# A parallel-mixer encoder block with product-key experts on one core: tile groups of 1, 2, 2 and 3, and part of the expert rows summed on TensorE

### What is the reference?

```python
h = h + mix @ w_out[l]                       # mix = gate_a * (oa @ w_branch_a) + gate_b * (ob @ w_branch_b)
h = h + peer_ffn(rmsnorm(h, g_ffn[l]), ...)  # below
return rmsnorm(h, g_final)

def one_chunk(args):                         # 128 tokens
    xk, ek, gk = args                        # ek: 8 heads x 16 experts of each token
    u = jnp.take(u_tab, ek, axis=0)
    a = jnp.einsum('cd,chkd->chk', xk, u)
    w = gk * jax.nn.gelu(a, approximate=False)
    vv = jnp.take(v_tab, ek, axis=0)
    return jnp.einsum('chk,chkd->cd', w, vv)
```

### What does the change do?

The groups become 1, 2, 2 and 3 tiles, so that five tiles are gathered (640 slots) and three are dense; the build has 96 batches of 4 tokens, not 64. Of the 640 additions of rows of the second table, 114 go to TensorE: 38, 40 and 36 of the first three tiles. ScalarE writes a diagonal matrix of the slot's weights, and two 512-column matmuls add the rows into `acc`, banks 2 and 3 of PSUM. These banks are used by attention and by the dense blocks, so such rows are added only between attentions, and VectorE adds the sum to `hcur` five times (`take_sum`). The lag between the two tables goes from 20 to 22 slots. The schedule's prices and its room are changed; it now puts 87, 88 and 137 slots in the fronts of groups 1, 2 and 3, and 328 in the dense part (19 of them in the builds). TensorE's order of work now holds the slots too.

```diff
 D = 1024
 DK = D // P
 NT = S // P
-SIZES = [1, 2, 3, 2]
+SIZES = [1, 2, 2, 3]
 GROUPS = len(SIZES)
 FIRST = [sum(SIZES[:g]) for g in range(GROUPS)]
 GT = max(SIZES)
 SLV = [len(range(i, SL, NV)) for i in range(NV)]
 Q_OFF, KA_OFF, QB_OFF, KB_OFF, GA_OFF, GB_OFF = 0, 512, 768, 1280, 1536, 2560
 ORDER = list(range(SIZES[0], NT)) + list(range(SIZES[0]))
-LAG = 20
+LAG = 22
+LEAD = 3
+ND = 4
+FRONT = 1.15
+SHARE = {"q": 1.0, "qb": 1.0, "gate": 0.25, "branch": 0.25, "wo": 0.25, "norm": 0.5, "sk": 0.5, "key": 0.7, "pair": 0.7, "expert": 1.0,
+         "build": 0.5}
 
...
+    return [(k, p, d, mb, FRONT) for k, p, d, mb in out]
 
 
 def dense_steps():
     n = DENSE
-    return [("build", 0.95, 1.45, 0.26)] * NBATCH + [("block", 3.45 * n, 0.15 + 0.134 * n, 1.05 + 0.066 * n)] * (NB + 2)
-def slots_at(lam, p, d, mb):
-    w = lam * max(p, 1.15 * d)
-    return max(min((w - d) / 2.6, (0.39 * w - mb) / 1.05), 0.0)
+    return [("build", 0.95, 1.45, 0.26, FRONT)] * NBATCH + [("block", 3.45 * n, 0.15 + 0.134 * n, 1.05 + 0.066 * n, 1.0)] * (NB + 2)
+def slots_at(lam, k, p, d, mb, room):
+    w, f = lam * room * max(p, 1.1 * d), SHARE.get(k, 0.0)
+    return max(min((w - d) / (2.6 - 1.25 * f), (w - p) / (1.72 * f) if f else w, (0.39 * w - mb) / 1.05), 0.0)
 
 
...
     lo, hi = 1.0, 8.0
     for _ in range(60):
         lam = (lo + hi) / 2
-        if sum(slots_at(lam, *c) for st in stages for _, *c in st) < total:
+        if sum(slots_at(lam, *c) for st in stages for c in st) < total:
             lo = lam
         else:
             hi = lam
     for i, steps in enumerate(stages):
         counts = []
         for k, *c in steps:
-            spent += slots_at(hi, *c)
-            assert k != "norm" or i == len(stages) - 2 or done >= SL * (min(sum(SIZES[:i + 2]), SLOTTED) - XB) + LAG + 4
+            spent += slots_at(hi, k, *c)
+            assert k != "norm" or i == len(stages) - 2 or done >= SL * (min(sum(SIZES[:i + 2]), SLOTTED) - XB) + LAG
             upto = min(int(spent + 1e-6), SL * sum(SIZES[:i + 1]), total)
             counts.append(upto - done)
             done = upto
...
+def rows_on_tensor():
+    places, win = [], 0
+    before = {0: 0}
+    for i in range(GROUPS):
+        last = None
+        for (k, *_), n in zip(front_steps(i + 1) if i + 1 < GROUPS else dense_steps(), SLOTS[i]):
+            if k != last and k in ("scores a", "block"):
+                win += 1
+            last = k
+            places += [(k, win)] * n
+    total = SLOTTED * SL
+    places += [("tail", win)] * LAG
+    on_pe, first, take, spent = [], [], {}, 0.0
+    groups = {}
+    for v in range(total):
+        k, w = places[v + LAG]
+        spent += SHARE.get(k, 0.0)
+        on_pe.append(spent >= 1)
+        spent = max(spent - on_pe[-1], 0.0)
+        key = (v // SL, w)
+        first.append(on_pe[-1] and key not in groups)
+        if on_pe[-1]:
+            groups[key] = v
+    for (t, w), v in sorted(groups.items()):
+        m = v + LAG
+        while m < v + LAG + 2 and m + 1 < t * SL + SL + LAG and places[m + 1][1] == w:
+            m += 1
+        assert m not in take
+        take[m] = t
+    for w in range(1, win + 1):
+        before[w] = sum(key[1] < w for key in groups)
+    return on_pe, first, take, before
+ON_PE, FIRST_ROW, TAKE, TAKEN = rows_on_tensor()
+PE_ROWS = [sum(ON_PE[:v]) for v in range(SLOTTED * SL + 1)]
 
 
...
                 return t, n - ring
             return (t - 1, SL - 1 - (SL - 1 - n) % ring) if t else None
 
-        def nth(t, n):
-            return t * SL + n + 1 + RING
+        def wait_added(eng, v):
+            if ON_PE[v]:
+                eng.wait_ge(s_vp, PE_ROWS[v + 1])
+            else:
+                eng.wait_ge(s_vd, v + 1 - PE_ROWS[v + 1])
 
         def normed(g, tt):
...
 
             def attention(g):
                 steps = list(attention_steps(g))
+                if TAKEN[g]:
+                    pe.wait_ge(s_sum, TAKEN[g])
                 wait_free(pe, *[(k, g, j) for k in ("qt", "qb") for j in range(NPAIR)])
                 wait_free(pe, *[(k, p) for k in ("kt", "kv") for p in range(NT)])
...
                     for _ in range(4 if i and i % 2 == 0 else 2):
                         yield
                 for tt in range(n):
+                    for _ in range(3):
+                        yield
                     if g == GROUPS - 1:
                         o = claim(("gt", tt))
                         pe.wait_ge(s_cidx, FIRST[g] + tt + 1)
                         pe.transpose(o[:, 0:P], eia, ident[:])
                         pe.transpose(o[:, P:2 * P], eib, ident[:])
                         full(pe.transpose(o[:, 2 * P:3 * P], gates[:, FIRST[g] + tt, :], ident[:]), ("gt", tt))
-                    for _ in range(4):
-                        yield
+                    yield
 
             def front(g):
...
                     gate_matrix(q)
                     yield
                 wait_free(pe, *LAST_GM)
+                pe.wait_ge(s_sum, TAKEN[GROUPS])
                 for b in range(NB + 2):
                     if b < NB:
...
                         rows_of_block(b - 2)
                     yield
 
+            def add_row(v):
+                n = v % SL
+                pe.wait_ge(s_diag, PE_ROWS[v + 1])
+                if FIRST_ROW[v] and PE_ROWS[v]:
+                    pe.wait_ge(s_sum, sum(FIRST_ROW[:v]))
+                pe.nop(nofuse=True)
+                pe.wait_ge(s_v_row[n % NV], v // SL * 16 * SLV[n % NV] + 16 * (n // NV + 1))
+                for j in range(2):
+                    ins = pe.matmul(acc[:, j * 512:(j + 1) * 512], diag[PE_ROWS[v] % ND][:], vbuf[n % NV][:, j * 512:(j + 1) * 512],
+                                    start=FIRST_ROW[v], stop=False, skip_group_check=True)
+                ins.then_inc(s_vp, 1)
+            def experts():
+                for m in range(SLOTTED * SL + LAG):
+                    if m >= LAG and ON_PE[m - LAG]:
+                        add_row(m - LAG)
+                    yield
+            slots = experts()
             for g in range(GROUPS):
-                for _ in front(g):
-                    pass
-            for _ in dense():
+                merge(g, front(g), slots)
+            merge(GROUPS, dense(), slots)
+            for _ in slots:
                 pass
 
...
                 act.wait_ge(s_dot, t * SL + (h + 1) * TOPK + RING)
                 act.activation(ga16[:, h % 2, :], a16[:, h % 2, :], ACT.Gelu).then_inc(s_gelu, 1)
 
+            def diagonal(v):
+                n, h = PE_ROWS[v], v // TOPK
+                act.wait_ge(s_w16, h + 1)
+                if n >= ND:
+                    act.wait_ge(s_vp, n - ND + 1)
+                act.activation(diag[n % ND][:], ident[:], ACT.Copy, scale=w16[:, h % 2, v % TOPK:v % TOPK + 1]).then_inc(s_diag, 1)
             def final_norm(t, h):
                 act.wait_ge(s_yd, 2 * t + 1)
...
                     if m % TOPK == 0 and 0 < m <= SLOTTED * SL:
                         head = m // TOPK - 1
                         gelu(head // NH, head % NH)
+                    if 0 <= v + LEAD < SLOTTED * SL and ON_PE[v + LEAD]:
+                        diagonal(v + LEAD)
                     if v >= 0:
                         t, n = v // SL, v % SL
...
                 dve.wait_ge(s_gelu, t * NH + h + 1)
                 dve.tensor_tensor(w16[:, h % 2, :], gates[:, t, h * TOPK:(h + 1) * TOPK], ga16[:, h % 2, :], ALU.mult).then_inc(s_w16, 1)
 
-            def add_row(t, n, b):
+            summed = []
+            def after_sums():
+                if summed:
+                    dve.wait_ge(*summed[-1])
+            def add_row(v, h):
+                t, n = divmod(v, SL)
                 dve.wait_ge(s_v_row[n % NV], t * 16 * SLV[n % NV] + 16 * (n // NV + 1))
-                dve.wait_ge(s_vd, nth(t, n) - 1)
-                if n % TOPK == 0:
-                    dve.wait_ge(s_w16, t * NH + n // TOPK + 1)
-                h = hcur[:, b, :]
+                after_sums()
+                dve.wait_ge(s_w16, v // TOPK + 1)
                 dve.scalar_tensor_tensor(out=h, in0=vbuf[n % NV][:], scalar=w16[:, n // TOPK % 2, n % TOPK:n % TOPK + 1], in1=h,
                                          op0=ALU.mult, op1=ALU.add).then_inc(s_vd, 1)
+                summed.append((s_vd, v + 1 - PE_ROWS[v + 1]))
+            def take_sum(m, h):
+                dve.wait_ge(s_vp, PE_ROWS[m - LAG + 1])
+                after_sums()
+                dve.tensor_tensor(h, acc, h, ALU.add).then_inc(s_sum, 1)
+                summed.append((s_sum, sum(k <= m for k in TAKE)))
 
             def final_norm(t, h, rows):
...
                         t, n = v // SL, v % SL
                         if n == 0:
                             dve.wait_ge(s_hc[t % 2], 16 * (t // 2 + 1))
-                        add_row(t, n, t % 2)
+                        if not ON_PE[v]:
+                            add_row(v, hcur[:, t % 2, :])
+                        if m in TAKE:
```

(27 more changed lines are left out.)

### Where does the old version spend its time?

The page is one execution under the profiler, slowest core; times in us unless marked ns, Lnnn a source line. Parts: engine busy times, 40 slices in busy tenths (PEclk is TensorE's granted clock), DMA queues, the critical chain, the costliest instruction groups (busy, mean ns, idle before and its releaser), DMA issues. The chain is left out here.

```text
span 3579.0 us, 33687 instructions
## 1 busy us (share of the span) xinstructions
PE 2511.7 (70%) x10511; PEld 1819.7 (51%) x10511; DVE 2762.2 (77%) x5383; ACT 608.4 (17%) x1181; POOL 1764.2 (49%) x1540
## 2 busy tenths in 40 slices
PE   7877787573487955761578561568988988988893
PEld 6676566462255534440356451465555555555551
DVE  3317987699999887999997799996766766667677
ACT  2411431001245110100342010340000000000000
POOL 0000656533665775333666633225655665656665
PEclk9988988786799977885799885669999999999997
DMA  5254979975898999764989975569999999999997
GB/s 184 78 216 148 349 276 413 395 256 173 311 339 285 387 396 401 285 205 146 338 311 372 412 275 204 189 224 381 405 405 405 408 407 405 407 408 405 409 401 294
DMA packets 317998, 1137.13 MB, mean 318 GB/s; under 512 B 32963, under 2 KB 64987, under 8 KB 300668
## 3 DMA queue, kind: packets, MB, share of 16 engines
q0 software_dynamic: 221184, 805.40, 59.9%
q1 hardware_dynamic: 96636, 329.57, 23.9%
HBM read 1104.96 MB, written 29.88 MB: 317 GB/s over the span
## 5 line engine op out<-in xcount | busy, mean ns | idle before, releaser
L1567 POOL DMA_INDIRECT ubuf<-in_peer_u_dram,idx x768 | 911.2, 1187 | 1370.2 <-DVE a L1486 828.7
L1501 DVE SCALAR_TENSOR_TENSOR hcur<-vbuf,w,hcur 128x1024 f32<-128x1024 f32 x768 | 986.9, 1285 | 234.2 <-DMA vbuf<-in_peer_v_dram,idx 229.7
L1486 DVE CUSTOM_DVE_ANT_0 ubuf<-ubuf,xn 128x1024 f32<-128x1024 f32 x768 | 938.7, 1223 | 181.6 <-DMA ubuf<-in_peer_u_dram,idx 175.5
L1567 POOL DMA_INDIRECT vbuf<-in_peer_v_dram,idx x768 | 852.8, 1110 | 421.8 <-issue 221.8
L912 PE MATMUL ps<-qxT,wbuf 128*128 128x256 f32 x1376 | 321.4, 388 | 25.8 <-DMA wbuf<-in_peer_v_dram 24.5
L912 PEld LDWEIGHTS ps<-qxT,wbuf 128*128 128x128 f32 x1376 | 268.4, 196 | 101.4 <-issue 39.3
L920 PE MATMUL ps<-wbuf,arena 128*128 128x512 f32 x520 | 252.7, 631 | 59.9 <-DVE arena L1479 59.9
L873 PE MATMUL ps<-qxT,wbuf 128*128 128x256 f32 (+2 forms) x1024 | 260.1, 413 | 12.3 <-DMA gwide<-in_skt_dram 11.3
L832 PE MATMUL ps<-gwide,wbuf 128*128 128x256 f32 (+2 forms) x1024 | 248.7, 400 | 9.5 <-ACT arena L1071 6.8
L873 PEld LDWEIGHTS ps<-qxT,wbuf 128*128 128x128 f32 x1024 | 192.5, 212 | 64.4 <-DMA gwide<-in_skt_dram 12.5
L832 PEld LDWEIGHTS ps<-gwide,wbuf 128*128 128x128 f32 x1024 | 188.0, 204 | 63.3 <-issue 11.3
(11 more groups left out here) (187 smaller groups left out, 3049.2 us busy)
## 6 DMA issues: line engine op xcount, KB each, us to landing
wbuf<-in_wpk_dram SPq DMA_DIRECT2D x114, 1024.0 KB, 8.1
wbuf<-in_ut_dram SPq DMA_DIRECT2D x86, 512.0 KB, 7.2
wbuf<-in_peer_v_dram SPq DMA_DIRECT2D x86, 512.0 KB, 9.4
kv<-in_ut_dram SPq DMA_DIRECT2D x42, 512.0 KB, 7.0
kv<-in_peer_v_dram SPq DMA_DIRECT2D x42, 512.0 KB, 9.7
ubuf<-in_peer_u_dram,idx POOLq DMA_INDIRECT x768, 10.4
vbuf<-in_peer_v_dram,idx POOLq DMA_INDIRECT x768, 10.4
g_scratch<-kv SPq DMA_DIRECT2D x11, 1024.0 KB, 4.9
```

Source lines behind the costliest of these rows:

```text
L1486: dve.tensor_tensor_reduce(ubuf[n % NU][:], ubuf[n % NU][:], xn[:, b, :], 1.0, 0.0, ALU.mult, ALU.add, a16[:, n // TOPK % 2, k:k + 1]).the ...
L1501: dve.scalar_tensor_tensor(out=h, in0=vbuf[n % NV][:], scalar=w16[:, n // TOPK % 2, n % TOPK:n % TOPK + 1], in1=h, op0=ALU.mult, op1=ALU.a ...
L1567: pool.indirect_dma_start(rows[n % ring][:], None, table[:, :], bass.IndirectOffsetOnAxis(indices[:, n:n + 1], 0)).then_inc(landed[n % rin ...
```

### How long did it take before?

| | before |
|---|---|
| time, median of 3 (lowest to highest) | 3,581.39 us (3,577.9 to 3,588.74) |
| profiled execution: its time, its span | 3,580.76 us, 3,579.0 us |
| PE busy | 2,511.7 us (70%) |
| DVE busy | 2,762.2 us (77%) |
| POOL busy | 1,764.2 us (49%) |
| ACT busy | 608.4 us (17%) |
| bytes moved by DMA | 1,137.13 MB, mean 318 GB/s |
| queue of the gathers | 805.40 MB, 59.9% of 16 engines |

### Did it help?

The kernel needs nearly the same time, 0.43% more.

The changed kernel takes 3,595.94 us (median of 6 runs, 3,591.93 to 3,608.27) for 3,581.86 us (6 runs, 3,577.9 to 3,588.74): ratio 1.0043, 95% interval 1.0024 to 1.0061. It is a little slower (0.4%), where 3,515 us, faster than before, was forecast with a range of 3,400 to 3,620 us.

What follows compares the result with a forecast made beforehand. TensorE was taken to bound the fronts, with its waits, and the dense blocks. Terms 347 + 1,530 (fronts) + 240 (builds) + 1,345 (blocks) + 60 (end) = 3,522, stated as 3,515 us for few slots left at the end; range 3,400 to 3,620 us.

Steps and rivals of the forecast that it cites:

- the dense blocks: The 128 blocks of the dense part: TensorE becomes the bound in place of transfers, 10.5 us each, 1,345 us, 263 more.
- the fronts: Stages of the seven later tiles before the gate-matrix builds: set by TensorE and its waits, about 1,530 us, 380 less.
- the builds and the tail: Gate-matrix builds go from 64 to 96, about 240 us for 178; the kernel's end takes 60 us.
- the division of TensorE's busy time by 85%: In the fronts: TensorE, busy 1,300 us at a share of 85%, gives about 1,530 us.
- what VectorE's relief is worth: In the fronts: 150 fewer slots take 377 us off VectorE, 114 moved additions 146 us; the fronts shorten by 380 us.
- The named way to the other side: TensorE's in-order waits in the fronts keep clock 0.81: fronts 1,695 us, blocks 10.7 each, kernel about 3,700 us; slower 0.24.

### Why was the prediction wrong?

**The main cause of the measured outcome.** The kernel is 14 us slower because the third dense tile costs slightly more than it and the moved additions free. Each of the 128 dense blocks went from 8.49 to 10.45 us and the gate matrix needs 96 batches for 64: 248 + 45 = 293 us more, against 277 us less in the fronts (queries, attention, gates, projection, norm and selection of experts of the seven later tiles) and 5 us less at the end. The two halves of the change, run apart, show it: the new groups and schedule with all rows left on VectorE took 3,659.55 us (78 more than before), and rows on TensorE with the old groups and slot counts 3,533.27 us (49 less, ratio 0.9868, 0.9843 to 0.9894). The part about TensorE's rows is a gain, the regrouping with its new schedule a loss that is larger. The two do not simply add up (29 us), as the rows were worth 64 us in the new groups.

**What the sum had.** Of the stages that the forecast added up to 3,522 us, the fronts took 106 us more, and the blocks, the builds and the end together 38 us less: 3,590, the span of the profiled execution. The time lies inside the wide range of 3,400 to 3,620 us, but on the other side of the kernel before than was forecast.

**Right: the dense blocks.** The forecast read 6.88 us of TensorE work per block for two tiles, scaled it by 1.5 and said that TensorE would take over from the transfers: 1,345 us. Measured were 1,330, with TensorE busy 98%. With a third of the row matmuls left out of the blocks the period fell from 10.45 to 9.69 us, so TensorE was the cause; and with 404 GB/s moving then, the transfers were next. The transfers were closer behind than the forecast's 9.3 us a block, which spread the slots evenly over 128 blocks: they run out near block 115 (the last dot product starts at 3,409.9 us) and are denser until then (309 slots in 115 blocks, 2.7 in a block, not 2.4). With 2.7 the forecast's own terms (1.05 MB of tables, 0.2 of gates, 1.05 a slot) give 4.1 MB, an estimate, or about 10 us at 406 GB/s. The Trainium skill, page "DMA: Bandwidth & Descriptors", section "Where 436 GB/s comes from", puts the limit of transfers between HBM and SBUF at about 358 GB/s for a core, half of what the stack gives two cores; here, where the program runs on one core, it held 404 to 406 GB/s for over 1,000 us, and the measurement decides.

**Right: the builds and the tail.** For the 96 batches of the gate matrix 240 us were forecast and 223 came; for the end 60 us, and 54 came.

**Wrong: the fronts.** The step that failed was the division of TensorE's busy time by 85%, a share that was read from no row (it was 62% before): with 1,300 us busy the fronts were to take 1,530 us, and they took 1,636. The busy time came out at 1,332 us and the share at 81%. Divided by 85% the measured 1,332 us would give 1,567, so 37 of the 106 us are the busy time, in which a row cost TensorE 2.2 us (249.5 us for 114) where 1.8 was forecast, and 69 are the share. The share failed because the whole front was held to be TensorE's. In the three-tile group TensorE was busy 95% of the gates phase and 86% of attention, but only 32 of the 102 us in which VectorE selects the experts. That phase comes once in every group. The three of them take 237 us, VectorE is busy 96% of that time and TensorE 118 us; they hold 119 of the 304 us that TensorE stood idle in the fronts. In the rest of the fronts it was busy 87%. At that share all through, its 1,332 us would have taken about 1,535 us, close to the forecast: the share fits the other phases, and the selection of experts, which VectorE sets, is what it left out. The Trainium skill, page "Perfetto Trace Analysis", section "Optimization Strategy", says that a kernel can have several regimes with the most contended engine changing between them; the phases of this front agree, with the DMA share at 1.00 in the gates phase before the change and TensorE busy 95% of it after, and VectorE busy 95 to 98% in the selection.

**Wrong in the same step: what VectorE's relief is worth.** The forecast counted on 380 us for some 520 us of VectorE work taken out of the fronts. Measured were 277 us, for 481 us of work. Moving additions of rows to TensorE shortened the fronts only by 48 us for 105 rows with the new groups, and by 32 us for 172 us of work with the old ones, where the slots and their bytes stay. With VectorE's slot work in the changed kernel's fronts cut by another 520 us they shrank by only 150 us. Additions moved into the gates phase made TensorE busier and saved nothing (203 us without, 206 with them in the new groups; 265 and 277 in the old). Additions moved into the selection of experts did: in the new groups it fell from 83, 83 and 123 us to 68, 67 and 102, which is all of the 48 us, and in the old groups by 66 us, of which the rest of the fronts took 34 back.

**The named way to the other side did not happen.** The forecast's strongest way to a slower kernel, about 3,700 us, had TensorE waiting in order for landed rows and diagonals at a clock of 0.81. The waits are there, 79 us in the fronts, but with constant tiles in place of rows and diagonals the kernel took 3,584.15 us for 3,595.94: 12 us. TensorE's idle time did not shrink (321 us of the fronts for 304); it went to the next waits, on the gates and on ScalarE's copies at the start of the next group. And the granted clock rose from 0.81 to 0.90 in the fronts, with TensorE busy 81% of them for 62%.

What stays open: how the best split would look. Both halves were only run with the counts of slots that their schedules gave, so what the new counts and the lag of 22 did is not told apart from the new groups; the old groups with rows given to TensorE only in the selection of experts were not tried. The kernel with a third of the row matmuls left out and the one with VectorE's slot work cut were each run once; their differences of 95 and 157 us are far above the 16 us between the fastest and the slowest run of the changed kernel.

### What carries over to other kernels?

Cut a stage into phases before dividing anything by a busy share, and price a change in each phase by the bound of that phase; work moved to an idle engine pays only where the first engine is the bound, here in the selection of experts and not in the gates. When work is moved from an engine with little slack to a stage that is bound by another resource, price the receiving stage first: the dense blocks had TensorE at 6.9 of 8.5 us, so the third tile used up the slack of 1.6 us and then added 2.0 us to each of 128 blocks. Of a change with two parts, run the parts apart: one alone was worth 49 us and the other alone cost 78.

### What did the runs show of the hardware?

- The granted clock follows how busy TensorE is kept: in the dense blocks 0.94 with 87% busy before and 0.99 with 98% after; in the selection of experts of the run with the rows on VectorE, with PE busy 4 of 123 us, 0.51, which is the 1.2 GHz level.
- A scores run of 16 TensorE instructions took 3.62 us with 256 columns and 5.32 us with 384, a row run of 12 instructions of 512 columns 5.31 us. From the start of one run to the next these are 3.45, 5.16 and 5.15 us: with no waits the time went by columns.
- A wait that was removed was hardly a gain: with 79 us of waits on landed rows and diagonals gone from TensorE the kernel was 12 us shorter.
- An addition of a 128x1024 row took VectorE 1.29 us; on TensorE it was two matmuls that kept it busy for 2.2 us, and 0.39 us of ScalarE for the diagonal.
